# Memory projection in a hybrid decoder step: high and low input rows side by side in one wide matmul

**Profiler page.** One profiled execution on the slowest core, in us unless ns is written; L12 is line 12 of the kernel. 1 busy time (PEld: TensorE's weight loads), 2 busy tenths in 40 slices (PEclk: granted clock), 3 DMA queues, 4 the chain that ended last, 5 costly groups with the idle time before them and its releaser, 6 DMA issues.

```text
span 3057.7 us, 62591 instructions
## 1 busy us (share of the span) xinstructions
PE 2963.3 (97%) x27548; PEld 2898.3 (95%) x27548; DVE 2049.7 (67%) x2301; ACT 1082.1 (35%) x1244; POOL 696.3 (23%) x336
## 2 busy tenths in 40 slices
PE   8999999999988899999999899999999999999997
PEld 8999999999978799988799899999999999999997
DVE  6516975354766632322222799999999899999998
ACT  5432112223212222311232455555555433333434
POOL 6974443333300244422234000000000100000000
PEclk9999999999989999999999999999999999999998
DMA  8773533322220133365643256665566875555542
GB/s 272 222 203 91 104 104 117 97 90 91 85 85 4 46 122 122 125 214 200 217 164 118 83 177 192 205 208 192 187 196 218 321 247 201 184 198 198 206 153 91
DMA packets 236224, 485.34 MB, mean 159 GB/s; under 512 B 25136, under 2 KB 137008, under 8 KB 225968
## 3 DMA queue, kind: packets, MB, share of 16 engines
q1 hardware_dynamic: 128880, 321.79, 32.4%
q10 hardware_dynamic: 96896, 95.64, 10.1%
q0 software_dynamic: 10176, 63.90, 5.6%
HBM read 396.24 MB, written 85.03 MB: 157 GB/s over the span
## 4 chain that ended last, share of the span: by engine, by line
PE 89%; DVE 8%; issue 1%; ACT 1%; DMA 1%; ACTq 0%; DVEq 0%
PE gp L1780 36%; PE mp L1920 23%; PE gp L1920 18%; DVE work L362 2%; PE gp L976 1%; PE mp L976 1%; PE mp L1390 1%; PE mp L1407 1%; PE gp L1829 1%; DVE work L1227 1%; PE gp L1872 1%; PE mp L1438 0%; PE mp L1419 0%; DVE lo L2462 0%; DVE sums L2453 0%
## 5 line engine op out<-in xcount | busy, mean ns | idle before, releaser
L1780 PE MATMUL gp<-xh,hi 128*128 128x260 f32 x3008 | 857.7, 285 | 1.2 <-DMA work<-in_consts 1.2
L1780 PE MATMUL gp<-xh,lo 128*128 128x260 f32 x3008 | 849.7, 282 | 0.0
L1780 PE MATMUL gp<-xl,hi 128*128 128x260 f32 x3008 | 847.0, 282 | 0.0
L1729 POOL TENSOR_TENSOR lo<-raw,hi 128x1024 fp32r<-128x1024 f32 x256 | 637.9, 2500 | 852.9 <-ACT hi L2003 832.3
L2003 ACT ACTIVATE hi<-raw 128x1024 fp32r<-128x1024 f32 x260 | 274.5, 1059 | 933.7 <-PE gp L1780 865.3
L1780 PEld LDWEIGHTS gp<-xh,hi 128*128 128x128 f32 x3008 | 566.0, 188 | 12.9 <-issue 7.7
L1780 PEld LDWEIGHTS gp<-xl,hi 128*128 128x128 f32 x3008 | 565.7, 188 | 0.6
L1780 PEld LDWEIGHTS gp<-xh,lo 128*128 128x128 f32 x3008 | 565.8, 188 | 0.0
L2140 ACT ACTIVATE hi<-sums 128x1024 fp32r<-128x1024 f32 x256 | 271.2, 1059 | 340.8 <-DVE sums L2453 230.7
L1920 PE MATMUL mp<-xs,hi 128*128 128x260 f32 x2048 | 376.0, 284 | 2.8 <-issue 1.8
L1920 PE MATMUL mp<-ub,hi 128*128 128x260 f32 x2048 | 375.1, 283 | 3.6 <-DVE work L2489 3.6
(11 more groups left out here) (394 smaller groups left out, 5014.8 us busy)
## 6 DMA issues: line engine op xcount, KB each, us to landing
raw<-in_w_up SPq DMA_DIRECT2D x128, 512.0 KB, 5.0
raw<-in_w_down SPq DMA_DIRECT2D x128, 512.0 KB, 4.6
ub<-u_scratch POOLq DMA_DIRECT2D x56, 1040.0 KB, 8.5
raw<-in_w_in SPq DMA_DIRECT2D x100, 512.0 KB, 3.5
u_scratch<-uh ACTq DMA_DIRECT2D x32, 910.0 KB, 8.0
u_scratch<-ul ACTq DMA_DIRECT2D x32, 910.0 KB, 9.4
raw<-in_w_k SPq DMA_DIRECT2D x32, 512.0 KB, 4.5
raw<-in_w_v SPq DMA_DIRECT2D x32, 512.0 KB, 4.5
```

The source lines that it names most:

```text
L1729: nc.gpsimd.tensor_tensor(lo[:, s, :], raw[:, s, :], hi[:, s, :].bitcast(F32), ALU.subtract).then_inc(lo_ready, 1)
L1780: last = nc.tensor.matmul(gp[:, par, h, 0:c1 - c0], w, m[:, c0:c1], start=a, stop=b)
```

**Old kernel.**

- median of 3 timed runs: 3059.8 us (3056.35 to 3060.24)
- span of the profiled execution: 3057.7 us
- TensorE busy: 2963.3 us, 97% of the span
- VectorE busy: 2049.7 us, 67%
- ScalarE busy: 1082.1 us, 35%
- GpSimd busy: 696.3 us, 23%
- first matmul of the memory projection: 9.57 us from the span's start
- first matmul of the input projection: 208.67 us

**Computes.**

```python
def memory_kv(mem, p):
    B, M, _ = mem.shape
    mn = rmsnorm(mem, p['g_mem'])
    mk = (mn @ p['wk_x']).reshape(B, M, XA_HEADS, XA_HD)
    mv = (mn @ p['wv_x']).reshape(B, M, XA_HEADS, XA_HD)
    return mk, mv
```

**Patch.**

`mh` and `ml` become the two halves of one tensor `mm`. In `mem_step`, the `hi` weight block meets both in one matmul of 512 moving columns, which fills a PSUM bank: the left half gets `hi*hi`, the right half `hi*lo`. The `lo` weight block then adds `lo*mh` into the left half (256 columns). In the last k step the order is turned, so that the wide matmul closes the sum. `stage_tile` now multiplies all 512 columns by `rstd` into `stg`, waits for itself, and adds the two halves; the addition signals `evac`. `over` repeats `rstd` for both halves. The input projection gets the same matmuls as before, written as `x_step`. Two helpers that nothing calls (`squares_and_hi`, `lows`) are deleted, and left out below.

```diff
--- before.py
+++ after.py
@@ -213,8 +213,8 @@
         sb("between", [P, OFF_Y - 2 * KT * T])
         with nc.sbuf_tensor("ul", [P, 2, 8, H2], F32R) as ul, nc.sbuf_tensor("uh", [P, 2, SEVEN, H2], F32R) as uh:
             pass
-        mh = sb("mh", [P, KT, NM], F32R)
-        ml = sb("ml", [P, KT, NM], F32R)
+        mm = sb("mm", [P, 2, KT, NM], F32R)
+        mh, ml = mm[:, 0, :, :], mm[:, 1, :, :]
         sb("after", [P, 2 * FT * T - 2 * KT * NM])
 
         gp = ctx.enter_context(nc.psum_tensor("gp", [P, 2, 2, 512], F32))
@@ -1762,7 +1762,23 @@
 
         @block.tensor
         def _(pe):
-            def product(t, par, units, u, moving, cols, ready=None, base=0, then=None, each=None):
+            def mem_step(par, k, wh, wl, first, final):
+
+                if not final:
+                    nc.tensor.matmul(gp[:, par, 0, :], wh, mm[:, :, k, :], start=first, stop=False)
+                last = nc.tensor.matmul(gp[:, par, 0, 0:NM], wl, mh[:, k, :], start=False, stop=False)
+                if final:
+                    last = nc.tensor.matmul(gp[:, par, 0, :], wh, mm[:, :, k, :], start=False, stop=True)
+                return last
+
+            def x_step(par, k, wh, wl, first, final):
+
+                for h, (c0, c1) in enumerate(two):
+                    for w, m, a, b in ((wh, xh, first, False), (wh, xl, False, False), (wl, xh, False, final)):
+                        last = nc.tensor.matmul(gp[:, par, h, 0:c1 - c0], w, m[:, k, c0:c1], start=a, stop=b)
+                return last
+
+            def product(t, par, units, u, step, ready=None, base=0, then=None, each=None):
 
                 pe.wait_ge(evac, t + 1)
                 last_unit = len(units) - 1
@@ -1773,31 +1789,18 @@
                             pe.wait_ge(ready, base + k0 + kt + 1)
                         wh = hi[:, s, kt * P:(kt + 1) * P]
                         wl = lo[:, s, kt * P:(kt + 1) * P]
-                        xhi, xlo = moving(k0 + kt)
-                        for h, (c0, c1) in enumerate(cols):
-                            for w, m, a, b in ((wh, xhi, kt == 0 and q == 0, False), (wh, xlo, False, False),
-                                               (wl, xhi, False, kt == UK - 1 and q == last_unit)):
-                                last = nc.tensor.matmul(gp[:, par, h, 0:c1 - c0], w, m[:, c0:c1], start=a, stop=b)
+                        last = step(par, k0 + kt, wh, wl, kt == 0 and q == 0, kt == UK - 1 and q == last_unit)
                         if each:
                             each(k0 + kt)
                     last.then_inc(unit_done, 1)
                     if then:
                         then(q)
 
-            def x_moving(k):
-                return xh[:, k, :], xl[:, k, :]
-
-            def m_moving(k):
-                return mh[:, k, :], ml[:, k, :]
-
-            def u_moving(k):
-                return uh[:, k, :], ul[:, k, :]
-
             two = ((0, H2), (H2, T))
 
-            def gemm_tile(name, n, t0, u0, moving=x_moving, cols=two, then=None, each=None):
-
-                product(n + t0, n % 2, ((2 * (n % 2), 0), (2 * (n % 2) + 1, UK)), 2 * n + u0, moving, cols,
+            def gemm_tile(name, n, t0, u0, step=x_step, then=None, each=None):
+
+                product(n + t0, n % 2, ((2 * (n % 2), 0), (2 * (n % 2) + 1, UK)), 2 * n + u0, step,
                         S("xl") if n == 0 else None, at("xl", name), then, each)
 
             def sum_squares(name, n, cols):
@@ -1831,8 +1834,6 @@
                     last.then_inc(unit_done, 1)
                 return last
 
-            mem = ((0, NM),)
-
             def gram(k):
 
                 for b in range(2):
@@ -1849,7 +1850,7 @@
                     nc.tensor.matmul(mp[:, 0, 0:NM], ones[:, :], acc[:, 0:NM], start=True, stop=True).then_inc(S("ss"), 1)
 
             for n in range(2 * KT):
-                gemm_tile("mem", n, 0, U_KV, m_moving, mem, then=sum_diagonal if n == 1 else None, each=gram if n == 0 else None)
+                gemm_tile("mem", n, 0, U_KV, mem_step, then=sum_diagonal if n == 1 else None, each=gram if n == 0 else None)
                 if n == KT + 4:
                     sum_squares("x", KT + 1, two).then_inc(S("ss"), 1)
                 if n == KT:
@@ -2001,16 +2002,6 @@
                 if not (isinstance(i, int) and ubase + RING * i < RING):
                     act.wait_ge(unit_done, i * RING + (ubase + s - (RING - 1)))
                 nc.scalar.activation(hi[:, s, :], raw[:, s, :], ACT.Copy).then_inc(hi_ready, 1)
-
...
             def root(k, n, mean, cols, to):
 
@@ -2290,35 +2281,20 @@
                 dve.wait_ge(S("acc"), (k + 1) + at("acc", name))
                 nc.vector.tensor_tensor(acc[:, 0:n], acc[:, 0:n], sq[:, k % 2, 0:n], ALU.add).then_inc(S("acc"), 1)
 
...
             def invert(k, n, r):
                 dve.wait_ge(S("root"), k)
                 lane.done(nc.vector.reciprocal(r[:, 0:n], r[:, 0:n]))
 
-            def stage_tile(n, t0, u0, cols, scale):
+            def stage_tile(n, t0, u0, scale):
 
                 s = n % 2
                 dve.wait_ge(unit_done, 2 * n + u0 + 2)
                 dve.wait_ge(S(f"stored{s}"), 16 * ((n + t0) // 2 + 1))
                 if KT + 2 <= n + t0 < 2 * KT + 2:
                     dve.wait_ge(S("v_tr"), n + t0 - KT - 1)
-                if cols == NM:
-                    nc.vector.tensor_tensor(stg[:, s, 0:NM], gp[:, s, 0, 0:NM], scale[:, 0:NM], ALU.mult).then_inc(evac, 1)
-                else:
-                    nc.vector.tensor_tensor(halves(stg[:, s, :]), gphalf(s), halves(scale[:, :]), ALU.mult).then_inc(evac, 1)
+                both = stg[:, s, 0:2 * NM].rearrange("p (a n) -> p a n", a=2)
+                lane.done(nc.vector.tensor_tensor(both, gp[:, s, 0, :].rearrange("p (a n) -> p a n", a=2), over(scale[:, 0:NM], 2, NM), ALU.mult))
+                nc.vector.tensor_tensor(stg[:, s, 0:NM], both[:, 0, :], both[:, 1, :], ALU.add).then_inc(evac, 1)
 
             def turned(n):
 
@@ -2344,7 +2320,7 @@
             for n in range(2 * KT):
                 if n == KT + 6:
                     invert(2, T, rstdx)
-                stage_tile(n, 0, U_KV, NM, rstd)
+                stage_tile(n, 0, U_KV, rstd)
                 if n < KT:
                     dve.wait_ge(S("xh"), n + 1 + at("xh", "x"))
                     nc.vector.scalar_tensor_tensor(out=xl[:, n, :], in0=X[:, n, :], scalar=pr("g_mix", n), in1=xh[:, n, :].bitcast(F32),
```

More of the change, by code:

```diff
@@ L2003, in split @@
                 nc.scalar.activation(hi[:, s, :], raw[:, s, :], ACT.Copy).then_inc(hi_ready, 1)
[L2005 to L2013, removed]
             def root(k, n, mean, cols, to):
@@ L2291, in accumulate @@
                 nc.vector.tensor_tensor(acc[:, 0:n], acc[:, 0:n], sq[:, k % 2, 0:n], ALU.add).then_inc(S("acc"), 1)
[L2293 to L2301, removed]
-                    else:
-                        nc.vector.tensor_tensor(xl[:, k, 0:n], src(k), xh[:, k, 0:n].bitcast(F32), ALU.subtract).then_inc(S("xl"), 1)
-                    if do_sq:
-                        accumulate(name, k, n)
             def invert(k, n, r):
```

**Effect.** The edit cost 0.59% of the run time.

The changed kernel takes 3076.0 us in the median (3075.1 to 3077.9), the kernel before 3058.3 us beside it: ratio 1.0059, interval 1.0046 to 1.0073. It is slower, by 18 us. The forecast was 3072.4 us, slower, by 12.6.

What follows compares the result with a forecast made beforehand. TensorE, busy 97% of the span, was taken to bound the kernel. A K half loss of 15.6 us less a V half gain of 3.0 made +12.6 us on 3059.8, so 3072.4 us, range 3058 to 3080.

Steps and rivals of the forecast that it cites:

- the shared resource: VectorE instructions with two SBUF operands and GpSimd's SBUF subtraction exclude each other; the added addition waits up to 2.36 us.
- The K half: Tiles 0 to 15: VectorE needs three turns per tile, GpSimd offers two; 6.94 us per tile, 15.6 us lost.
- case A: K tile with GpSimd idle when the eviction's signal comes: next evac after 5.36 us.
- case B: K tile with a GpSimd instruction already waiting when the eviction's signal comes: next evac after 8.51 us.
- rival 1: K tiles: accumulate slips in before GpSimd if ScalarE's split is 0.23 us late; steady 6.22 us, time 3062.4; chance 0.15.
- The V half: Addition's wait hidden; thirteen tiles save 0.34 us each, less two longer evictions on the chain: 3.0 us gained.
- weight-load floor of 119 ns: TensorE: the weight load before each matmul, not its 256 columns, was taken to set the spacing of about 119 ns.
- Rival 3: TensorE: some 12 ns excess stays with every matmul, wide one 225 ns; V half gives 2 us less, 3074.4; chance 0.12.
- What is given back: V half: longer eviction costs 0.7 us at the tile behind the reciprocal and another 0.7 after the last tile.
- the third turn: K tiles: the added addition is VectorE's third instruction excluded by GpSimd's, which offers only two turns per tile.

Runs made afterwards that it cites:

- The width series: Changed kernel with single V tiles' products replaced by matmuls of one width each; mean spacings 112 ns at 128 columns, 121 at 256, 235 at 512; no kernel time given.

**Why the prediction was right, and where it was off.**

**What bounds it, and the shared resource: right.** The added addition waited for GpSimd as the low part and the accumulate did. The trace shows that (2.20 us), the version with 8 elements shows that its length hardly matters, and the one with half-length subtractions that GpSimd's turn is what it waits for. The Trainium skill's rule ("SBUF — State Buffer", section "SBUF: two separate sides"), that a VectorE instruction with two SBUF inputs and a GpSimd instruction that reads SBUF shut each other out for a whole instruction, agrees with all of them (1.60 us for 8 elements, 0.42 us for 256 where GpSimd's subtractions are half as long).

**The K half, cases A and B: right.** Predicted 5.36 and 8.51 us in turn, measured 5.39 and 8.15. evac(2) was predicted at 45.6 us and came at 45.23, and apart from one gap the two cases went on in turn to the end of the half. Tile 18 was predicted at 139.6 and started at 140.02; the K half lost 16.0 us (108.43 - 92.40) where the working gave 15.6. That closeness is in part luck, for two misses cancel. Case B, which came seven times, is 0.36 us shorter than I had it, so evac(15) came at 132.54 and not at 134.2. Then tile 17 took 140.02 - 132.65 = 7.37 us where I had 5.4: TensorE's clock had fallen to 0.51 behind its idle 2.1 us, a cost that the working did not have.

The one other gap was rival 1 at work. Between evac(3) at 50.62 us and evac(4) at 56.60, ScalarE's copy was 0.35 us late, more than the 0.23 us at which the prediction said the order would turn:

```profile
52.14 1.30 DVE L2326 SCALAR_TENSOR_TENSOR xl<-work,prm,xh 128x520 fp32r<-128x520 f32 x1 [1.52 <-ACT xh L2054]
```

The accumulate slipped in ahead of GpSimd (0.69 us from 53.36; GpSimd's next began at 53.66), and the gap was 5.98 us, where rival 1 had 6.22. The delay came once, so the steady 6.2 us of rival 1 did not occur. But it shifted the turns by one: the last gap before tile 17, evac(14) at 124.38 to evac(15), was case B and not case A as predicted. That is why TensorE stood idle before tile 17.

**The V half: the term that was mis-sized.** The wide matmul was taken at 216 ns, from f32 rows of the same number of TensorE cycles. Matmuls of the changed kernel in a V tile, and the transposes at the head of this tile and of the one two tiles earlier:

```profile
194.35 0.38 PE L1819 MATMUL mp<-ident,work 128*128 128x128 f32 x2
...
206.01 0.38 PE L1819 MATMUL mp<-ident,work 128*128 128x128 f32 x2
...
206.58 0.40 PE L1768 MATMUL gp<-mm,hi 128*128 128x512 f32 x1
206.82 0.28 PE L1769 MATMUL gp<-mm,lo 128*128 128x256 f32 x1
206.93 0.39 PE L1768 MATMUL gp<-mm,hi 128*128 128x512 f32 x1
```

From wide to narrow it is 0.24 us, from narrow to wide 0.11. A V tile takes (206.01 - 194.35) / 2 = 5.83 us, 0.09 less than before, not 0.34. Thirteen tiles give 1.1 us instead of 4.4. The reason I gave for the saving was wrong with it: "Four more columns cost nothing" is a difference of under 2 ns between two stretches of different company, and I read a weight-load floor of 119 ns into it. The width series puts that floor at 112 ns and the column at 0.45 ns; 256 columns are bound by their columns. Two loads in place of three are then worth little, since 768 columns per k step stream in either version. Rival 3 (an excess with every matmul, 225 ns) was nearer in size, and is wrong in its form: 320 columns would take 145 ns by it and take 147 to 149, but 512 would take 225 and take 233 to 235.

The isolated gap of N/2.4 + 2.5 ns in the Trainium skill ("TensorE: Matmul & The Clock Gate", section "Back-to-back issue gap") would make 512 columns 216 ns, 320 columns 136: the measurements are 233 to 235 and 147 to 149, and they decide. For a stream with a weight load before each matmul the same section has other figures, about 81 ns at 128 columns and 131 ns at 512; here these were 112 and 233 to 235 ns, so they do not fit either. The consequence that the prediction drew from the isolated gap, that the edit saves almost nothing on TensorE, came out (about 3077 us by it, 3076.0 measured); the figures did not.

**What is given back: right.** The chain of the changed kernel in order of time, at tile 22's eviction and at the last one:

```profile
172.14 3.42 DVE work L2286
175.57 0.70 DVE work L2296
176.30 0.43 DVE work L2297
...
223.70 0.70 DVE work L2296
224.42 0.43 DVE work L2297
```

Reciprocal, multiply and addition follow each other; against the earlier trace rows each place costs about 0.7 us. So the V half lost 0.35 us where I had it gain 3.0.

**Sum.** 16.0 + 0.4 makes 16.4 us at the start of the input projection (225.1 against 208.7), and the span is 16.0 us longer; the forecast's 12.6 misses by the V half's 3.3 us and the K half's 0.4. The medians differ by 17.8 us, and their interval reaches down to 14. The direction never hung on the mis-sized term: it came from the third turn.

**What to carry to other kernels.**

Where VectorE and GpSimd both work from SBUF, count the turns: a VectorE instruction with two SBUF operands waits for what GpSimd's current instruction still has to run, whatever its own length, and a third such instruction against two of GpSimd's changes the period of the whole loop. A result that can be read from PSUM needs no turn. And before trading weight loads for width, measure one matmul at three widths: only below the width where the load is the floor is a saved load time saved.

**What was not expected of the hardware.**

- float32r matmuls with a weight load each are spaced 112 to 113 ns at 128 and 192 columns and, from 256 columns (119 to 121 ns) on, take 0.44 to 0.46 ns per further column, up to 233 to 235 ns for 512, at granted clock 1.00. f32 ones take 216 ns for 256 columns and 429 for 512, 0.83 ns per column, twice the 0.417 ns of 2.4 GHz to within half a per cent. The float32r column is 8% slower than a cycle, the f32 one is not slower than two.
- 512 moving columns from two separate runs cost the same as from one (236 against 235 ns).
- TensorE's granted clock fell to 1.2 GHz twice in the K half, behind idle times of 2.08 and 2.11 us between tiles (0.50 from 105.45 us, 0.51 from 132.65), and not behind four others of 2.05 to 2.29 us. The first fall cost next to nothing, because TensorE had to wait again a tile later; the second cost 1.8 us (tile 17 took 7.37 us in place of some 5.6).
- When the low part ends, a GpSimd instruction that is already waiting goes ahead of VectorE's next one: in every gap of 8.15 us the accumulate waited out a whole subtraction (2.92 us).
